# A two-block model on one core: 32 modulation row sums placed in the first expert stage, and half-column starts of X and Z in the RWKV scan

## The edit

The 16 context sums (layer 0, `c_ctx`) and the sums 0 to 15 of layer 1 leave the scan, which keeps five (16 to 20 of layer 1), spread over the levels. A new class, `GroupModulation`, does the 32 in the first expert stage: in each of its eight groups two rows of the one kind behind the first pair's slot weights and two of the other behind the second pair's. Its loads are 1 MB each, 16 of them, and two of 512 KB for `c`; they stand in the queue that refills the ring. In the scan, A and NZ act on every other column alone; ScalarE copies the unit matrix to the other columns, ahead of the scan for the first step and behind the emptying of v_tok for each later one. The next step's A product stands beside level 2 in place of level 1.

```diff
@@ -67,6 +67,8 @@
            "r": 47328, "i": 80096, "th": 209280, "h": 217472}
 CF_EARLY = 1
 CONF_AT = {"u": PARTS_AT[0], "parts": (71904, 88288), "w": (198880, 170304, 104672), "sig": 121056, "inverse": 125152, "factors": 125664, "last_factors": 129824}
+GROUP_SIDE = 2
+GROUP_AT = {"w": 189312, "silu": (197504, 201600), "sums": 205696}
 SCAN_AT = {"mod_w": 215904, "mod_silu": (90720, 84576)}
 EVEN_AT = {"r": 104768, "i": 121152, "th": 137536, "h": 153920, "Kc": 170304, "Ks": 186688, "filters": 203072,
            "both": 47328, "sum1": 88288, "diff1": 96576, "conv": 88288, "inv": 96480, "even": 224000}
@@ -437,6 +439,45 @@
             def all_done(self, dve):
                 dve.wait_ge(*self.step.at(len(self.jobs)))
+        class GroupModulation:
+            def __init__(self, n_groups):
+                self.n_groups = n_groups
+                self.buf = place("group_mod_w", GROUP_AT["w"], [P, GROUP_SIDE, D])
+                self.c = [place("group_mod_silu", a, [P, D]) for a in GROUP_AT["silu"]]
+                self.here, self.c_here, self.silu, self.step, self.placed = (signal("group_mod_" + n) for n in ("here", "c_here", "silu", "step", "placed"))
+                self.sums = place("group_mod_sums", GROUP_AT["sums"], [P, 2, GROUP_SIDE])
+            def load_c(self, sp):
+                for j in range(2):
+                    at = vec_at["c_2_row"] + j * D
+                    sp.dma_start(self.c[j][:], A["vectors"][:, at:at + D]).then_inc(self.c_here.sem, 16)
+            def load(self, sp, g, layer):
+                if g or layer:
+                    sp.wait_ge(self.step.sem, GROUP_SIDE * (2 * g + layer))
+                at = vec_at[f"mod_rows_{layer}_{GROUP_SIDE * g}"]
+                sp.dma_start(self.buf[:].rearrange("p u d -> p (u d)"), A["vectors"][:, at:at + GROUP_SIDE * D]).then_inc(self.here.sem, 16)
+            def silu_of_c(self, act):
+                act.wait_ge(self.c_here.sem, 32)
+                for j in range(2):
+                    nc.scalar.activation(self.c[j][:], self.c[j][:], ACT.Silu).then_inc(self.silu.sem, 1)
+            def vector(self, dve, g, layer):
+                to, c = (mods[1], self.c[0]) if layer else (mod_c, self.c[1])
+                dve.wait_ge(self.here.sem, g * 32 + 16 * (layer + 1))
+                for i in range(GROUP_SIDE):
+                    w = self.buf[:, i]
+                    nc.vector.tensor_tensor_reduce(w, w, c[:], 1.0, 0.0, ALU.mult, ALU.add, self.sums[:, layer, i:i + 1]).then_inc(self.step.sem, 1)
+                dve.wait_ge(self.step.sem, g * (2 * GROUP_SIDE) + GROUP_SIDE * (layer + 1))
+                nc.vector.tensor_tensor(to[:, bass.ds(g * GROUP_SIDE, GROUP_SIDE)], self.sums[:, layer, :], self.sums[:, layer, :], ALU.max).then_inc(self.placed.sem, 1)
         def finish_modulation(l):
@@ -894,7 +935,7 @@
             for j in range(N_STEP):
                 last, more = j > 0, j + 1 < N_STEP
                 for l in range(1, TOP + 1):
-                    beside_u = {1: [("A", j + 1, 0, 0)] if more else [], 3: [("y", j - 1, 0, 0)] if last else [],
+                    beside_u = {2: [("A", j + 1, 0, 0)] if more else [], 3: [("y", j - 1, 0, 0)] if last else [],
                                 4: [("BR", j, 0, 0)], 5: [("NR", j + 1, 0, 0)] if more else []}.get(l, [])
                     steps.append(([("U", j, 0, l), ("U", j, 1, l)], beside_u))
                     if l < TOP:
@@ -945,7 +986,7 @@
                 level_of.update({job: here for job in turned + straight})
             emptied = sorted(jobs, key=lambda job: (level_of[job], job[0] not in ("U", "X", "Z"), number[job]))
             last_of_level = {level_of[job]: job for job in emptied if not by_act(job)}
-            beside = [job for here, job in sorted(last_of_level.items()) if 0 < here][:len(side)]
+            beside = [job for here, job in sorted(last_of_level.items()) if 0 < here][2::N_STEP * TOP // len(side)][:len(side)]
             done_at = {}
             n_by = [0, 0]
             for job in emptied:
@@ -955,6 +996,7 @@
             with ExitStack() as st:
                 pe_did, dve_did, act_did, pool_did = (signal("rw_" + n) for n in ("pe", "dve", "act", "pool"))
+                unit_in_place = signal("rw_unit_in_place")
                 later = Modulation(st, side, at=(SCAN_AT["mod_w"], SCAN_AT["mod_silu"]))
                 with nc.Block() as block:
                     @block.sync
@@ -1093,6 +1135,12 @@
                     @block.scalar
                     def _(act):
+                        def unit_columns(j):
+                            for x, which in ((X2[j % 2], 1), (Z2[j % 2], 0)):
+                                nc.scalar.activation(x[:, :, which::2], bcast(same[:, which::2], BLK), ACT.Copy).then_inc(unit_in_place.sem, 1)
+                        unit_columns(0)
                         later.silu_of_c(act)
                         for job in emptied:
                             name, j, d, l = job
@@ -1106,6 +1154,8 @@
                                 to = {"b_tok": b_tok, "k_tok": k_tok, "v_tok": vt2[j % 2], "rhs": rhs, "sa": sa}[name]
                                 ins = nc.scalar.activation(to[:], banked(job), ACT.Copy)
                             ins.then_inc(act_did.sem, 1)
+                            if name == "v_tok" and j + 1 < N_STEP:
+                                unit_columns(j + 1)
                     @block.vector
                     def _(dve):
@@ -1119,13 +1169,17 @@
                             X, Z, NR = (x[j % 2] for x in (X2, Z2, NR2))
                             mine = slice(d * CT, (d + 1) * CT)
                             if name == "A":
-                                vlink(tt(X[:], banked(job), bcast(first, BLK), ALU.mult))
-                                ins = tt(X[:], X[:], bcast(same, BLK), ALU.add)
+                                dve.wait_ge(unit_in_place.sem, 2 * j + 1)
+                                at = slice(0, None, 2)
+                                vlink(tt(X[:, :, at], banked(job)[:, :, at], bcast(first[:, at], BLK), ALU.mult))
+                                ins = tt(X[:, :, at], X[:, :, at], bcast(same[:, at], BLK), ALU.add)
                             elif name in ("NR", "BR"):
                                 ins = tt((NR if name == "NR" else BR)[:, :, :], two_banks(job), bcast(masks["strict_incl"], BLK), ALU.mult)
                             elif name == "NZ":
-                                vlink(tt(Z[:], banked(job), bcast(first_t, BLK), ALU.mult))
-                                ins = tt(Z[:], Z[:], bcast(same, BLK), ALU.add)
+                                dve.wait_ge(unit_in_place.sem, 2 * j + 2)
+                                at = slice(1, None, 2)
+                                vlink(tt(Z[:, :, at], banked(job)[:, :, at], bcast(first_t[:, at], BLK), ALU.mult))
+                                ins = tt(Z[:, :, at], Z[:, :, at], bcast(same[:, at], BLK), ALU.add)
                             elif name == "U":
                                 mask = level(l).rearrange("p (m b) -> p m b", b=2 ** l).unsqueeze(1).to_broadcast([P, CT, C // 2 ** (l + 1), 2 ** l])
                                 ins = tt(part(U[l][:, mine, :], l, 0), halves(job, l), mask, ALU.mult)
@@ -1148,7 +1202,6 @@
                                 sided += n_side
                                 later.vector(dve, u, u + n_side)
                         later.all_done(dve)
-                        finish_context_modulation()
         def rwkv_output(proj, y, kd_sum, g2, ahead):
@@ -2024,7 +2077,7 @@
                 load(sp, i, 0)
-            def run(region, aside=None, load_also=None, scalar_also=None, closing=None):
+            def run(region, aside=None, load_also=None, scalar_also=None, closing=None, sums=None):
                 one_hot_bytes = 4 * KT * GS
                 G = place(tag + "_G", SOURCE_AT, [P, KT, GS], F32R)
                 Gw = place(tag + "_Gw", SOURCE_AT + one_hot_bytes, [P, KT, GS])
@@ -2117,6 +2170,9 @@
                             else:
                                 load(sp, i, group)
+                        if sums is not None:
+                            sums.load_c(sp)
+                            sums.load(sp, 0, 0)
                         for part in range(len(in_quarters) // 2):
                             for k in range(k_per):
                                 if k < k_per - 1:
@@ -2128,6 +2184,10 @@
                         for g in range(n_groups):
                             for j in range(len(in_quarters) if g == 0 else 0, U if g < n_groups - 1 else U - RING):
                                 refill(j, g)
+                                if sums is not None and j == U // 2 - 1:
+                                    sums.load(sp, g, 1)
+                            if sums is not None and g < n_groups - 1:
+                                sums.load(sp, g + 1, 0)
                         if scalar_also is not None:
```

(13 more changed lines are left out.)

## What the kernel has to compute

```python
# first block, 512 tokens, 8 heads of 64, two directions
def step(s, inp):
    r_t, w_t, k_t, v_t, kk_t, b_t = inp
    sa = jnp.einsum('dbhvk,dbhk->dbhv', s, -kk_t)
    s = s * w_t[..., None, :] + sa[..., None] * b_t[..., None, :] + v_t[..., None] * k_t[..., None, :]
    return s, jnp.einsum('dbhvk,dbhk->dbhv', s, r_t)
...
# 32 experts, each token takes 2; D 1024, D_EXPERT 512, float32
    return (jax.nn.silu(xb @ w_gate[e]) * (xb @ w_up[e])) @ w_down[e]
...
# second block, 2 layers
def _adaln(cvec, w_mod, b_mod, n_chunks):
    m = jax.nn.silu(cvec) @ w_mod[:, :n_chunks * D_MODEL] + b_mod[:n_chunks * D_MODEL]
    return [m[:, None, j * D_MODEL:(j + 1) * D_MODEL] for j in range(n_chunks)]
...
sh1, sc1, g1, sh2, sc2, g2 = _adaln(c, w_mod[l], b_mod[l], N_MOD)
cm = _adaln(c_ctx[None], w_mod[l], b_mod[l], 2)          # layer 0 alone
```

## Where the time went without the edit

| | |
|---|---|
| time, median of 3 runs | 2753.78 us (2751.8 to 2754.7) |
| the profiled execution | 2761.54 us, span 2759.5 us |
| busy over the span | PE 86%, PEld 51%, DVE 46%, ACT 21%, POOL 5% |
| mean DMA rate over the span | 263 GB/s, 727.03 MB |
| the 37 row sums of the scan, DVE L436 | 46.5 us, mean 1257 ns |
| median from issue to landing of a 2 MB unit, second block's experts (`in_exp_w`) | 17.3 us |
| the same, first block's `in_moe_w_gate` | 12.3 us |

### One profiled run, no edit

How to read it: one execution, slowest core, us unless ns; L and a number is a source line. 1 busy time by engine, 2 the same in 40 slices (tenths; PEclk the granted TensorE clock), 3 DMA queues, 4 the chain that set the end, 5 groups by cost and what they waited for, 6 DMA issues and landing times. The chain is left out here.

```text
span 2759.5 us, 41191 instructions
## 1 busy us (share of the span) xinstructions
PE 2377.7 (86%) x18000; PEld 1406.4 (51%) x18000; DVE 1275.7 (46%) x2107; ACT 574.2 (21%) x840; POOL 135.9 (5%) x99
## 2 busy tenths in 40 slices
PE   8977477777999999899777799898989779999897
PEld 6865476755444454487335644343337464434343
DVE  6777766565333333587666602222138741222113
ACT  4335110123111110262402310010022431101001
POOL 0000000022000000000110300000000030000000
PEclk9988788888999999999778899999999899999999
DMA  6560233154999999642011689999973258999997
GB/s 227 175 229 13 86 88 89 48 204 160 428 424 419 417 418 406 268 125 92 6 46 47 267 340 427 426 428 428 427 268 88 76 201 328 427 427 427 428 426 284
DMA packets 132642, 727.03 MB, mean 263 GB/s; under 512 B 12551, under 2 KB 66055, under 8 KB 97480
## 3 DMA queue, kind: packets, MB, share of 16 engines
q1 hardware_dynamic: 102952, 693.83, 62.5%
q10 hardware_dynamic: 29536, 30.93, 3.4%
HBM read 722.63 MB, written 2.10 MB: 263 GB/s over the span
## 5 line engine op out<-in xcount | busy, mean ns | idle before, releaser
L2171 PE MATMUL ps<-s_ring,s_c_XG 128*64 128x512 f32 x2016 | 458.5, 603 | 35.0 <-DMA s_ring<-in_exp_w 30.0
L2171 PEld LDWEIGHTS ps<-s_ring,s_c_XG 128*64 128x64 f32 x2016 | 150.5, 139 | 313.7 <-issue 297.9
L2274 PE MATMUL ps<-s_ring,s_c_hidT 128*64 128x512 f32 x1024 | 236.9, 617 | 28.9 <-DMA s_ring<-in_exp_w 18.5
L2099 DVE SCALAR_TENSOR_TENSOR s_xT<-ps,s_mod_l,s_xT 128x512 f32<-128x512 f32 x128 | 87.3, 745 | 323.2 <-PE ps L2088 323.2
L2171 PE MATMUL ps<-s_ring,s_m_XG 128*64 128x512 f32 x1024 | 226.2, 594 | 0.0
L2274 PEld LDWEIGHTS ps<-s_ring,s_c_hidT 128*64 128x64 f32 x1024 | 77.8, 141 | 176.2 <-issue 170.4
L2171 PEld LDWEIGHTS ps<-s_ring,s_m_XG 128*64 128x64 f32 x1024 | 72.0, 137 | 139.1 <-issue 138.1
L2402 DVE SCALAR_TENSOR_TENSOR s_c_Y_lo<-ps,s_c_w_slot,s_c_Y_hi 128x512 fp32r<-128x512 f32 x32 | 22.7, 747 | 229.7 <-ACT s_c_Y_hi L2345 229.7
L374 PE MATMUL ps<-s_src_part,s_w_hi_at 128*128 128x512 f32 x384 | 125.3, 408 | 0.6 <-DVE s_src_part L1647 0.6
L2097 DVE TENSOR_TENSOR s_xT<-ps,s_xT 128x512 f32<-128x512 f32 x128 | 80.5, 681 | 94.8 <-PE ps L2088 93.2
L2274 PE MATMUL ps<-s_ring,s_m_hidT 128*64 128x512 f32 x512 | 113.6, 595 | 0.3 <-ACT s_m_hidT L2336 0.3
(11 more groups left out here) (633 smaller groups left out, 4348.8 us busy)
## 6 DMA issues: line engine op xcount, KB each, us to landing
s_ring<-in_exp_w SPq DMA_DIRECT2D x174, 2048.0 KB, 17.3
s_ring<-in_moe_w_gate SPq DMA_DIRECT2D x32, 2048.0 KB, 12.3
s_ring<-in_moe_w_up SPq DMA_DIRECT2D x32, 2048.0 KB, 13.4
s_ring<-in_moe_w_down SPq DMA_DIRECT2D x32, 2048.0 KB, 12.8
s_mod_w_at<-in_vectors SPq DMA_DIRECT2D x64, 512.0 KB, 3.9
s_mod_w<-in_vectors SPq DMA_DIRECT2D x48, 512.0 KB, 4.5
s_ring<-in_exp_w SPq DMA_DIRECT2D x32, 512.0 KB, 8.2
s_ring<-in_exp_w SPq DMA_DIRECT2D x16, 1024.0 KB, 14.5
```

Of the source, the lines that this page charges most:

```text
L2099: ins = nc.vector.scalar_tensor_tensor(xT[:, d, :], ps[:, bank, :], out_gate(d), xT[:, d, :], ALU.mult, ALU.add)
L2171: last = nc.tensor.matmul(ps[x * SLOTS:(x + 1) * SLOTS, bank + fh, :], XG[:, k, c0:c0 + SLOTS], columns(w[x], at), start=(k == 0), stop=(k ...
L2274: last = nc.tensor.matmul(ps[rows, DOWN + half, :], hidT[:, f, rows], columns(w[x], at), start=(f == 0), stop=(f == nj - 1))
```

## On the chip

Run time stayed within half a per cent, up by 0.24%.

| | before | after |
|---|---|---|
| median of 19 runs each | 2751.8 us | 2757.22 us |
| ratio, with its 95% interval | | 1.0024 [1.0014, 1.0033] |
| the profiled execution | 2761.54 us | 2758.23 us |
| scan, first TensorE product to last y, in the traces | 251.0 us | 228.7 us |
| first expert stage, first gather to last scatter, in the traces | 489.3 us | 510.9 us |

The kernel became slower by 0.24%, 6.6 us of 2752 by the ratio (5.4 us by the medians). So the traces tell what happens in a stage, and the timed runs how much it comes to.

A forecast was written before the change was run, and what follows sets the result against it. It took the scan as bound by the TensorE-VectorE chain and the first expert stage by TensorE and DMA, both nearly full. 36 us off and 23 on made 13 us faster: 2740 us, between 2722 and 2760.

The forecast's parts named there:

- 36 us gained in the scan: Scan: 31 us from the moved sums and 5 us from half columns for X and Z.
- the chain between TensorE and VectorE: Scan: the two engines pass small results back and forth, and this takes the time of its 250 us.
- The sums of the scan: Scan: three quarters of the 32 moved sums' 42 us stand on the TensorE-VectorE chain, 31 us off.
- Half the columns for the beginnings of X and Z: Scan: four passes a step save some 0.3 us each, 10 us in eight steps, half counted.
- The price of the expert stage: First expert stage: 17.8 MB more, 42 us of transfer, partly hidden; the remaining 23 us become waits for weights.
- the dips of the DMA rate: First expert stage: dips to about 340 GB/s leave 2.3% unused, hiding 11 us of transfer in eight groups.
- the stage's start: First expert stage: the queue is not yet full at the start, which hides some 4 us of transfer.
- the ring's lead: First expert stage: weights land 13.3 us after issue, 17.3 us where TensorE waits for them; hides 4 us.
- VectorE takes the sums there unseen: First expert stage: VectorE, busy for 140 of 400 us, takes the sums without a wait that matters.
- The strongest way to the other side: Sums mostly fill VectorE's waiting: scan gives 15 us, expert stage pays 30, 2769 us; slower had chance 0.17.

The follow-up runs named there:

- the move alone: Against the kernel before: 32 sums moved to the expert stage, X and Z on all columns, no ScalarE unit columns, A product beside level 1; 2761.73 us, ratio 1.0032.

## Review

### Why the prediction was wrong

The forecast was 2740 us: 36 us gained in the scan, 23 us paid in the first expert stage. The kernel went from 2751.8 to 2757.22 us, ratio 1.0024 [1.0014, 1.0033].

**The main cause.** The 32 rows' loads, 16.8 MB and 1 MB for `c`, left a scan that has 85 GB/s of transfers and went to an expert stage whose DMA engines were already at 420 GB/s, of the 427 that they reach there after the change. The expert stage pays 21.6 us for them: 489.3 us became 510.9. With the same sums there but 15 of the 16 loads cut to 64 KB it took 489.2 us and the kernel 2738.43 us; with the loads whole and the sums cut to 32 of 1024 columns it took 510.6 us and the kernel 2761.21 us. The scan gives back only about 15 us (21.6 - 6.6; 12 to 14 by the run with the expert stage's loads cut). Most or all of that comes from the transfers that left it: with the loads of the scan cut and every sum left in place, the kernel before gained 9 to 12 us.

**The sums of the scan were put on the chain between TensorE and VectorE at 31 us, three quarters of the time of the 32 that moved; this is the step that failed.** It was read from VectorE's maskings of a U product that start with no idle time right behind a sum. That shows only that the product was ready by then, not how long it had been, nor that TensorE was waiting for the mask. In the trace before, TensorE waits for VectorE for 38.4 us of the scan in all, and only 5.5 us of that is for a U result, which leaves no room for 31 us of such waits. With the 37 sums cut to 32 columns and all loads kept, 36 us less on VectorE, these waits fell by 5 us, to 33.0, and the kernel took 2758.02 us against 2752.17, no gain at all. With the loads cut and the sums whole it took 2743.61 us against 2752.9. With both cut it took 2738.16 us; whether the sums cost anything once the transfers are gone (0 to 8 us) is not settled by that, as the intervals overlap.

The transfers of the scan had no term in the sum at all, though the row that it was read from shows a DMA share of 0.29. In profiled executions the scan with its rows' transfers took 248 to 254 us (four kernels, VectorE busy for 102 to 146 us), and without them 229 to 239 us (six kernels, VectorE busy for 101 to 147 us). The means, 251.4 and 235.6 us, are 16 us apart. (The kernel with every sum done twice is left out: it has 189 us of VectorE and took 276.7 us.) 32 loads that nothing reads, put into the changed scan, cost 11 to 16 us.

**Half the columns for the beginnings of X and Z were counted at 5 us.** The passes did fall from 0.69 to 0.42 us, but alone, with the sums where they were, they gave a ratio of 0.9999 [0.9985, 1.0012]. Beside the move they may be worth 2 us (1.0024 for the whole change, 1.0032 for the move alone, with intervals that overlap).

**The price of the expert stage, 23 us, was right in size and kind:** 42 us of transfer, less what could hide in the dips of the DMA rate to about 340 GB/s (estimated at 11 us), in the stage's start and in the ring's lead (4 us each), became 21.6 us. The dips are gone in the trace after; what the start and the lead hid no run shows apart. That VectorE takes the sums there unseen was right too (23 us less work for it changed nothing).

**The strongest way to the other side** that the prediction named was that the sums mostly fill time in which VectorE would wait for TensorE anyway, with 15 us for the scan, 30 us for the expert stage and 2769 us in all. Its mechanism is what the trace shows: with the sums gone, VectorE's wait for U products rose from 43.9 to 72.3 us. Its 15 us for the scan agree with the measurement by luck, for they came from transfers, which it had not counted either.

**What the "issue" waits of the scan are.** DMA in 200 us of the scan, before:

```profile
q1 hardware_dynamic: 4745, 17.27, 29.8%
q8 instruction: 47, 0.77, 1.6%
...
s_mod_w_at<-in_vectors SPq DMA_DIRECT2D x32, 512.0 KB, 3.6
```

and after:

```profile
q8 instruction: 51, 0.84, 1.8%
q1 hardware_dynamic: 246, 0.88, 1.3%
...
s_mod_w_at<-in_vectors SPq DMA_DIRECT2D x1, 512.0 KB, 3.6
```

47 and 51 packets of 16 KB carry 0.77 and 0.84 MB of instructions, beside the rows. A whole scan has 57 or 58 of them for TensorE's 14720 instructions (7360 weight loads and 7360 products). The traces keep the start and the length of every packet, so each wait can be laid beside them. Over the eleven profiled executions TensorE has 246 "issue" waits of over 0.25 us in the scan, and every one ends 1.18 to 1.61 us after the end of such a packet, while of its 288 other waits of that length 39 do, not far from the 30 or so that chance would give with a packet every 4 us. So in these traces an "issue" wait of the scan is a wait for the next 16 KB of TensorE's own instructions. The Trainium skill, "Runtime: NRT & Kernel Launch", section "Instruction fetch mechanics", says that each engine's sequencer fetches its instructions by DMA in blocks of 16 KiB while it executes the current ones; the packets' size agrees. It also holds that the fetch is hidden; here it is not, at 17 to 34 us of waits in ten of the eleven scans, and the measurement decides.

This fits with sums that can be shortened without gain: TensorE needs VectorE's result and its own instructions, and where one wait shrinks the other grows. With the sums short, its waits for VectorE fell from 38.4 to 33.0 us and those for instructions rose from 22.8 to 34.3; with the sums done twice, those for VectorE rose to 60.9 us and those for instructions fell to 1.3.

**What stays open** is how the rows' transfers lengthen the scan. Two things move with them in the traces. The waits for instructions are 22, 23, 28 and 34 us in the four scans with row transfers, and 17 to 18 us in four and 23 to 24 us in two of the six without. And TensorE's busy time is 185 to 196 us with and 175 to 187 us without. Busy time times granted clock is 160 to 165 us in all eleven scans, so the busy time follows the clock. The clock difference is in the timed runs too: the granted clock of the whole execution is 0.928 to 0.930 in the means of the kernels with the rows' transfers in the scan, 0.931 to 0.934 without them, and 0.920 with the sums done twice, which adds work on VectorE and no byte. An instruction packet itself takes no longer beside the rows (1.09 to 1.12 us in the mean of a scan with them, 1.12 to 1.17 without). If the transfers delay it, they do so before it starts, and no run shows that, since no kernel moved the instructions' fetch by itself. Nor is it shown whether the lower clock comes from the transfers or from the waits that change with them, nor why short sums beside whole transfers made the kernel slower by 0.27% and not merely no faster.

### What to carry to other kernels

Work that is moved takes its bytes with it: price the transfers in both stages, in the one that they leave too, and move loads only to a stage whose DMA rate leaves room for them (here 420 of 427 GB/s left 2%, and 17.8 MB cost 21.6 us). An instruction that starts with no idle time proves nothing about how early its input was ready; before a gap filler is put on the critical path, sum up how long the other engine waits for this one (here 38.4 us, 5.5 of them behind a U result), which bounds what shortening it can give in waiting, or shorten it alone. Where a profile puts waits down to nothing that it shows, in a stage of many small instructions, compare their ends with the instruction packets. Compare more than one profiled execution of a stage that runs at a changing granted clock before a difference of a few per cent in it is believed.

### What the runs showed that was not expected

- Transfers at 85 GB/s, a DMA share of 0.29, lengthen a scan of small matrix products by 12 to 16 us of 250, while TensorE waits for none of them.
- TensorE waits in this scan for its own instructions, 17 to 34 us in ten of eleven profiled executions: all 246 "issue" waits of over 0.25 us end 1.18 to 1.61 us after a 16 KB instruction packet.
- Less VectorE work in that scan gains nothing while transfers run, more of it costs: 36 us less gave a ratio of 1.0027, 43 us more (189.2 busy after 146.4) cost 22 to 24 us. The scan's added time was TensorE's busy time at a granted clock of 0.75; its idle time stayed at 63 us, as longer waits for VectorE took the place of those for instructions.
- The same code of the scan took 228.7, 231.8 and 239.5 us in three executions, with TensorE busy for 178, 175 and 184 us at granted clocks of 0.91, 0.93 and 0.88.
- The expert stage runs at 427 GB/s for 400 us on end. The Trainium skill, "DMA: Bandwidth & Descriptors", section "Specifications", has a fabric ceiling of 435 GB/s, with which this mean agrees, and a limit of about 358 GB/s from memory for one core, half of what a memory stack gives to two; with one core at work the measured 427 GB/s lies above that, and the measurement decides.
